# Modulation products in quarters and halves between matmul units, and attention scores issued before the preceding weight transposes

**Profiler page.** The page is one execution under the profiler, slowest core; times in us unless marked ns, Lnnn a source line. Parts: engine busy times, 40 slices in busy tenths (PEclk is TensorE's granted clock), DMA queues, the critical chain, the costliest instruction groups (busy, mean ns, idle before and its releaser), DMA issues.

```text
span 2062.7 us, 33157 instructions; the slowest of 8 cores (2044.8 to 2062.7 us)
## 1 busy us (share of the span) xinstructions
PE 1831.6 (89%) x12355; PEld 976.0 (47%) x12355; DVE 845.1 (41%) x1425; ACT 606.2 (29%) x1263; POOL 351.5 (17%) x482
## 2 busy tenths in 40 slices
PE   0116999989999999999898999999999999999997
PEld 0115666546566545555344444444444444444443
DVE  4004574367778773666588501001010010033067
ACT  3105453255656664666235400000000001000000
POOL 1130221212111014101012032221222211111100
PEclk9999999999999999999999999999999999999999
DMA  9999699778886239542979299875666654986765
GB/s 228 160 145 174 126 122 146 119 96 121 111 121 92 42 42 135 61 66 35 210 213 188 58 145 141 114 103 91 82 82 82 81 72 72 174 162 104 130 192 199
DMA packets 270541, 249.42 MB, mean 121 GB/s; under 512 B 10448, under 2 KB 252592, under 8 KB 265008
## 3 DMA queue, kind: packets, MB, share of 16 engines
q0 software_dynamic: 249216, 167.80, 62.6%
q1 hardware_dynamic: 21168, 79.50, 12.0%
HBM read 391.91 MB, written 23.12 MB: 201 GB/s over the span
## 4 chain that ended last, share of the span: by engine, by line
PE 63%; DVE 13%; DMA 8%; issue 5%; ACT 5%; another core or an unknown queue 4%; POOL 1%; DVEq 1%; ACTq 0%; POOLq 0%; SPq 0%
PE pp_S L1182 14%; PE pp_ps L1182 14%; DMA sb_slot<-w_ada 6%; PE pp_H L1196 6%; PE pp_S L1196 6%; PE pp_ps L730 5%; DVE sb_sS L1843 4%; PE pp_ps L1196 4%; PE pp_ps L734 4%; DVE sb_nmx L1848 3%; ACT sb_P L1240 2%; PE pp_S L734 2%; DMA sb_adaX<-w_ada 2%; PE pp_ps L1097 2%
## 5 line engine op out<-in xcount | busy, mean ns | idle before, releaser
L1182 PE MATMUL pp_S<-sb_h2T,sb_slot 128*128 128x512 bf16 x1408 | 315.8, 383 | 7.4 <-ACT sb_h2T L1240 7.4
L1182 PE MATMUL pp_ps<-sb_h2T,sb_slot 128*128 128x512 bf16 x1408 | 311.1, 379 | 0.0
L1182 PEld LDWEIGHTS pp_S<-sb_h2T,sb_slot 128*128 128x128 bf16 x1408 | 138.4, 99 | 175.7 <-issue 14.1
L1182 PEld LDWEIGHTS pp_ps<-sb_h2T,sb_slot 128*128 128x128 bf16 x1408 | 137.7, 98 | 165.7
L425 POOL DMA_DIRECT2D sb_slot<-w_f x176 | 130.6, 773 | 427.0 <-PE pp_ps L1182 397.8
L747 PE MATMUL pp_H<-sb_c_act,sb_slot 128*128 128x1 bf16 x512 | 14.8, 165 | 152.9 <-DMA sb_slot<-w_ada 152.9
L730 PE MATMUL pp_ps<-sb_hT,sb_half 128*128 128x512 bf16 x592 | 145.8, 394 | 0.0
L1240 ACT ACTIVATE sb_P<-sb_sS,sb_nmx 128x640 bf16<-128x640 f32 x128 | 105.0, 821 | 115.9 <-DVE sb_nmx L1848 115.8
L2058 DVE TENSOR_TENSOR sb_actT<-sb_sgb,pp_S 128x512 bf16<-128x512 f32 x44 | 30.3, 688 | 262.5 <-PE pp_S L1182 262.5
L2058 DVE TENSOR_TENSOR sb_actT<-sb_sgb,pp_ps 128x512 bf16<-128x512 f32 x44 | 30.3, 688 | 258.3 <-PE pp_ps L1182 258.3
L730 PE MATMUL pp_ps<-sb_hT,sb_slot 128*128 128x512 bf16 x528 | 121.4, 386 | 9.5 <-ACT sb_th L1240 5.6
(11 more groups left out here) (212 smaller groups left out, 2535.0 us busy)
## 6 DMA issues: line engine op xcount, KB each, us to landing
sb_slot<-w_f POOLq DMA_DIRECT2D x176, 256.0 KB, 8.5
sb_slot<-w_ada POOLq DMA_DIRECT2D x80, 512.0 KB, 17.5
sb_ringE<-w_f POOLq DMA_DIRECT2D x44, 512.0 KB, 7.3
sb_xb<-xs SPq DMA_DIRECT2D x16, 1024.0 KB, 19.0
sb_slot<-w_in POOLq DMA_DIRECT2D x64, 256.0 KB, 11.6
sb_half<-w_in POOLq DMA_DIRECT2D x64, 256.0 KB, 10.5
sb_slot<-w_o POOLq DMA_DIRECT2D x20, 512.0 KB, 12.9
sb_x1p<-xs SPq DMA_DIRECT2D x8, 1024.0 KB, 13.2
```

The lines of the kernel that those rows point to most:

```text
L1182: mm = pe.matmul(ps[b_ + part], slot16[i][:, kc, part * 256 + c0:part * 256 + c0 + 128], h2T[:, kc, th_ * 512:(th_ + 1) * 512], start=kc = ...
```

**Starting point.**

| | before |
|---|---|
| time, median of 3 runs | 2073.37 us (2072.15 to 2110.72) |
| profiled execution, its own time | 2064.3 us |
| span of its slowest core (core 2) | 2062.7 us (cores 2044.8 to 2062.7) |
| mean granted TensorE clock of the cores | 0.982 to 0.990 |
| TensorE matmul busy | 1831.6 us, 89% |
| VectorE, ScalarE, GpSimd busy | 845.1, 606.2, 351.5 us |
| attention steps, core 2 | about 399 to 779 us of the span |

**Reference program.**

```python
D_MODEL, BATCH, SEQ, CHUNK, N_PAST_CHUNKS = 2048, 4, 2048, 64, 8
# group A: 16 heads of 64; group B: 8 heads of 128; D_FF = 5632

def reference(x, c, w_ada, b_ada, w_in, rel_bias, attn_norm_g, lb_logits, gnorm_g, w_o,
              ln1_g, ln1_b, w_ffn_in, w_ffn_out, ln2_g, ln2_b):
    c_act = jax.nn.silu(c)
    mod = c_act @ w_ada[layer] + b_ada[layer]
    shift1, scale1, gate1, shift2, scale2, gate2 = [m[:, None, :] for m in jnp.split(mod, N_MOD, axis=-1)]
    h = _layernorm(x) * (1.0 + scale1) + shift1
    mix = _token_mixer(h, w_in[layer], ...)   # chunked softmax attention and an HGRN2 recurrence, then @ w_o
    x = _layernorm(ALPHA * x + gate1 * mix, ln1_g[layer], ln1_b[layer])
    h = _layernorm(x) * (1.0 + scale2) + shift2
    x = _layernorm(ALPHA * x + gate2 * _swiglu(h, w_ffn_in[layer], w_ffn_out[layer]), ...)
    return x

# attention, per chunk of 64 frames over its own and the 8 chunks before:
s = jnp.einsum('bthd,bjhd->bhtj', qc, kb).astype(jnp.float32) * scale + bias
p = jax.nn.softmax(s, axis=-1).astype(vb.dtype)
o = jnp.einsum('bhtj,bjhd->bthd', p, vb)
```

**Change tried.** Blocks 8 to 23 are no longer computed in one piece. Blocks 8 to 10 go in quarters (16 matmuls) around I and F or K units, block 11 in halves after its Q units, blocks 12 to 19 in halves within an attention step and at its end, and blocks 20 to 23 in quarters after successive FFN tiles. The accumulators of blocks 8 to 19 get their own PSUM columns in place of a turn in the rotation of the projection units. Most blocks finish later than before, and a block's completion is signalled after its last part. In attention, the first scores of the next step are now issued ahead of the transposes of this step's second pair; blocks 12 to 18 move about one step later. The order of the FFN's modulation loads among its weight loads shifts for blocks 21 to 23.

```diff
-ADA_ATTN = {(0, 1): 12, (0, 4): 13, (0, 7): 14, (1, 2): 15, (1, 5): 16, (2, 0): 17, (2, 3): 18, (3, 4): 19}
-ADA_FFN = {6: 20, 10: 21, 14: 22, 18: 23}
+ADA_ATTN = {(0, 2): 12, (0, 5): 13, (1, 0): 14, (1, 3): 15, (1, 6): 16, (2, 1): 17, (2, 4): 18, (3, 4): 19}
+ADA_FFN = {6: 20, 11: 21, 16: 22, 21: 23}
+def ada_quarter(j, th):
+    for j0, nb in ADA_FFN.items():
+        i = 2 * j + th - (2 * j0 + 1)
+        if 0 <= i < 4:
+            return nb, 4 * i
+    return None
 def attn_units(ga, s):
...
     for gr in range(4):
         put(three, [("F", gr, 0, 0), ("F", gr, 0, 1)] + [("I", gr, T) for T in range(4)])
         put(three, [("F", gr, 1, 0), ("F", gr, 1, 1)] + [("I", gr, T) for T in range(4, 8)])
-        if gr > 0:
-            put(three, [("A", 7 + gr)])
     put(three, [("K", 0, 1, 0), ("K", 0, 1, 1), ("K", 0, 2, 0), ("K", 0, 2, 1)] + [("V", 0, T) for T in range(4, 12)])
     put(three, [("Q", 0, 0, 0), ("Q", 0, 0, 1), ("K", 0, 3, 0), ("K", 0, 3, 1)] + [("V", 0, T) for T in range(12, 16)])
-    put(three, [("Q", 0, 1, 0), ("Q", 0, 1, 1), ("A", 11)])
+    put(three, [("Q", 0, 1, 0), ("Q", 0, 1, 1)])
     for ga in range(4):
         for s in range(8):
             put(two, [u[:-2] for u in attn_units(ga, s) if u[-1] == 16])
-            if (ga, s) in ADA_ATTN:
-                put(two, [("A", ADA_ATTN[ga, s])])
     for n in range(8):
         gr, tg = n // 2, 2 + n % 2
         put(three, [("F", gr, tg, 0), ("F", gr, tg, 1), ("QB", gr, tg, 0), ("QB", gr, tg, 1)])
...
         bank[name] = b
         before[name] = last.get(b)
         last[b] = name
-    for nb in range(20, 24):
-        bank["A", nb] = 5
-        before["A", nb] = ("A", nb - 1) if nb > 20 else None
+    for nb in range(8, 24):
+        bank["A", nb] = 7 if nb < 12 else (4 if nb < 20 else 5)
+        before["A", nb] = ("A", nb - 1) if nb not in (8, 12, 20) else None
     return bank, before
...
         after("wo", 1, 7)
         load_wo(0, 2, "wo", 0, "again")
         for j2 in range(22):
-            if j2 in (4, 6, 8, 10):
-                load_ada(18 + j2 // 2)
+            if j2 == 4:
+                load_ada(20)
             load_f1(j2)
+            if j2 in (6, 8, 11):
+                load_ada({6: 21, 8: 22, 11: 23}[j2])
         for n in range(44):
             nb, g4 = n // 11, n % 11
             if n < 12:
...
                 nb, = arg
                 place, sem = ada_place(nb)
                 once(sem, "A", nb)
-                for j in range(4):
+                if nb == 8 and lo == 0:
+                    pe.wait_ge(a_mod.h, a_mod.at("T1"))
+                for j in range(lo // 4, hi // 4):
                     for kc in range(16):
-                        mm = pe.matmul(bank[:, j:j + 1], place[:, kc, j * 128:(j + 1) * 128], c_act[:, kc:kc + 1], start=kc == 0, stop=kc == 15)
-                pe_unit.inc(mm, *name)
+                        mm = pe.matmul(bank[:, 256 + j:257 + j], place[:, kc, j * 128:(j + 1) * 128], c_act[:, kc:kc + 1], start=kc == 0, stop=kc == 15)
+                if hi == 16:
+                    pe_unit.inc(mm, *name)
                 return
             if kind == "F" and arg[1] < 2:
                 gr, tg, hh = arg
...
             x_tr(T)
         for gr in range(4):
             unit("F", gr, 0, 0)
+            if gr > 1:
+                unit("A", 6 + gr, lo=8, hi=12)
             if gr == 0:
                 x_tr(4)
             unit("F", gr, 0, 1)
+            if gr > 1:
+                unit("A", 6 + gr, lo=12, hi=16)
             if gr == 0:
                 x_tr(5)
             else:
...
             if gr > 0:
                 ln_tr(6 + 2 * gr)
             unit("I", gr, 6)
+            if gr > 0:
+                unit("A", 7 + gr, lo=0, hi=4)
             unit("I", gr, 7)
             if gr > 0:
+                unit("A", 7 + gr, lo=4, hi=8)
                 ln_tr(7 + 2 * gr)
-                unit("A", 7 + gr)
         unit("K", 0, 1, 0)
+        unit("A", 10, lo=8, hi=12)
         unit("K", 0, 1, 1)
+        unit("A", 10, lo=12, hi=16)
         k_tr(3, 0)
         unit("K", 0, 2, 0)
         unit("K", 0, 2, 1)
...
         for T in range(12, 16):
             unit("V", 0, T)
         unit("Q", 0, 1, 0)
+        unit("A", 11, lo=0, hi=8)
         unit("Q", 0, 1, 1)
-        unit("A", 11)
+        unit("A", 11, lo=8, hi=16)
         def before_a(ga, T):
...
                 sem, count = evac(("Q", 0, 1, 1)) if UNIT_BANK[("Q", 0, 1, 1)] == 2 else evac(("Q", 0, 1, 0))
                 pe.wait_ge(sem.h, count)
-                pe.wait_ge(v_ev.h, v_ev.at("A", 11))
                 pe.wait_ge(v_state.h, v_state.at("h", 3, 1))
+            if pair == 1 and (ga, T - 8) in ADA_ATTN:
+                unit("A", ADA_ATTN[ga, T - 8], lo=0, hi=8)
+            elif pair == 0 and was is not None and (was[0], was[1] - 8) in ADA_ATTN:
+                unit("A", ADA_ATTN[was[0], was[1] - 8], lo=8, hi=16)
             off = (T - 8) * 128
             invalid = (12 - T) * 128
...
                 if was is not None:
                     pe.wait_ge(v_on.h, v_on.at("copy", *was))
                 else:
-                    pe.wait_ge(a_mod.h, a_mod.at("T1"))
+                    pe.wait_ge(v_ev.h, v_ev.at("A", 11))
             elif before_a(ga, T) is not None:
                 pe.wait_ge(a_oT.h, a_oT.at("a", *before_a(ga, T)))
             pe.wait_ge(a_pt.h, a_pt.at(ga, T, pair))
...
                 def piece(i):
                     unit(*pieces[i][:-2], lo=pieces[i][-2], hi=pieces[i][-1])
-                scores(ga, T, 0)
+                if was is None:
+                    scores(ga, T, 0)
                 piece(0)
                 if was is not None:
                     p_v(*was, 1)
...
                 piece(2)
                 p_v(ga, T, 0)
                 piece(3)
+                if s < 7 or ga < 3:
+                    scores(*((ga, T + 1) if s < 7 else (ga + 1, 8)), 0)
                 p_tr(ga, T, 1)
                 if was is not None:
                     o_tr(*was)
-                if (ga, s) in ADA_ATTN:
-                    unit("A", ADA_ATTN[ga, s])
         def tr_at(n, p):
...
                 pe_unit.inc(mm, "f1", j, th_, "gu"[part])
             if n_ in after:
                 h2_tr(after[n_])
-            if th_ == 1 and j in ADA_FFN:
-                unit("A", ADA_FFN[j])
-            if (j, th_) == (19, 1):
+            if ada_quarter(j, th_) is not None:
+                nb, lo = ada_quarter(j, th_)
+                unit("A", nb, lo=lo, hi=lo + 4)
+            if (j, th_) == (24, 1):
                 pe.wait_ge(v_ev.h, v_ev.at("A", 23))
                 pe_tr.inc(pe.transpose(ps[5][0:16, 128:256], modfm[:, 80:96], ident_f[:]), "mod3")
...
         h2_copy(7)
         for n_ in range(6, 88):
             silu(n_)
-            if F1[n_] == (20, 0):
+            if F1[n_] == (25, 0):
                 a.wait_ge(pe_tr.h, pe_tr.at("mod3"))
                 a.wait_ge(mod_out[0].h, mod_out[0].at("all"))
                 a_mod.inc(act(modT[0:16, :], ps[5][0:16, 128:256], AF.Copy), "T3")
...
             elif kind == "J":
                 ins = v.tensor_copy(out=isb[:, ga - 8, 512:1024], in_=bank)
             else:
-                ins = v.tensor_tensor(out=modfm[:, 4 * ga:4 * ga + 4], in0=bank[:, 0:4], in1=bada[:, 4 * ga:4 * ga + 4], op=ALU.add)
+                ins = v.tensor_tensor(out=modfm[:, 4 * ga:4 * ga + 4], in0=bank[:, 256:260], in1=bada[:, 4 * ga:4 * ga + 4], op=ALU.add)
             v_ev.inc(ins, *name)
         for T in range(8):
...
             if gr < 3:
                 stats(T + 3)
             ln_b(T + 1)
-            proj("A", 7 + gr)
+            if gr > 1:
+                proj("A", 6 + gr)
             h_chain(gr)
         proj("K", 0, 1, 1)
+        proj("A", 10)
         stats(14)
         stats(15)
         h_tok(3, 0)
...
         def add_max(ga, T, pair):
             v.wait_ge(pe_s.h, pe_s.at(ga, T, pair))
+            was = before_a(ga, T)
+            if pair == 0 and was is not None and (was[0], was[1] - 8) in ADA_ATTN:
+                proj("A", ADA_ATTN[was[0], was[1] - 8])
             for h in (2 * pair, 2 * pair + 1):
                 v.wait_ge(btab_in[ga % 2][h].h, btab_in[ga % 2][h].at(ga))
             if pair == 1:
...
                 if was is not None:
                     o_scale(*was)
                 proj(*ends[-1])
-                if (ga, s) in ADA_ATTN:
-                    proj("A", ADA_ATTN[ga, s])
         v.wait_ge(v_ev.h, v_ev.at("A", 19))
         v_mod.inc(v.tensor_scalar(out=modfm[:, 64:80], in0=modfm[:, 64:80], scalar1=1.0, scalar2=None, op0=ALU.add), "sc2")
...
         h2_d(7)
         for n_ in range(5, 88):
             f1_mul(n_)
-            if F1[n_][1] == 1 and F1[n_][0] in ADA_FFN:
-                proj("A", ADA_FFN[F1[n_][0]])
+            if F1[n_][1] == 0 and F1[n_][0] - 2 in ADA_FFN:
+                proj("A", ADA_FFN[F1[n_][0] - 2])
         v.wait_ge(g2_in.h, g2_in.at("row"))
         for nb in range(4):
```

**After the run.** The edit saved 0.62% of the run time.

The change makes the kernel slightly faster: the ratio of its time to the time of before is 0.9938, 95% interval 0.9915 to 0.9961. In time that is about 13 us (8 to 18), inside the forecast range. The medians, 2063.82 us beside 2075.04 us for the kernel before, are of seven runs each and include one execution each in a slower state (2114.55 and 2110.72 us), which the ratio leaves out. The slowest core of the profiled execution (core 1) spans 2063.1 us, the fastest (core 7) 2033.8 us.

The account below looks back on a forecast made before the run. TensorE was taken to bound attention and its surrounding projections, losing only short waits and half-clock stretches. The terms 11 + 7.5 + 5 - 5 = 18.5 us off 2073 gave about 2055 us, range 2042 to 2069 us.

Parts of the forecast that it names:

- The scores' gain: Attention steps: the next step's scores fill 32 waits of the second pair's transposes for exp, about 11 us off.
- Block 12's wait: Attention's second step: wanted one step later with its load issued as before, wait and clock loss vanish, about 7.5 us off.
- The other half-clock stretches: Clock dips behind other blocks, such as block 11: split blocks spare three or four of them, about 5 us off.
- The history stage: Block 10's first quarter, wanted earlier, waits for a load issued no earlier: 4 us charged, plus 1 us for block 9.
- The FFN: FFN stage: its blocks start where they did, so nothing changes there.

**Why the prediction was right, and where it was not.**

The prediction, about 18 us off to 2055 us with a range of 2042 to 2069 us, held the time: the kernel ran at 0.9938 of the time before (0.9915 to 0.9961), about 13 us less. Its main reason was right. Its account of the loads was too hopeful in both places where it spoke of them, and part of the agreement is luck: what it missed at block 12 was in part made up by a gain of the scores that was larger than forecast.

The main cause of the measured outcome is the order of the scores. In each of 32 attention steps TensorE had stood for up to 0.6 us between the transposes of two heads, waiting for the second head's exp, 11.3 us together. The next step's scores, 0.69 us of matmuls that need nothing from that exp, now run in the gap. With this edit alone, and every modulation block whole and in its old place, the kernel ran at 0.9936 (0.9921 to 0.9951), all of the gain. The split of the modulation blocks without it ran at 1.0005 (0.997 to 1.004). It gained in attention and lost in the history stage.

**The scores' gain, forecast at 11 us.** The mechanism was right, and so was the size of the wait itself: 11.3 us before, 0.3 us with the scores alone. What the forecast left out is that other time goes with the wait: with the scores alone attention fell from 376.7 to 360.2 us on the mean of the cores, 16.5 us, of which idle time is 10.6 us and clock 3.6 us. The kernel's time fell by 13.2 us (10 to 16), so a part of the 16.5 us may be a difference between the two traced executions. The prediction had put the end of the half-clock stretches in attention down to the split alone, but each part alone removes much of it: the clock loss in attention went from 7.1 to 3.5 us with the scores alone and whole blocks, and to 1.4 us with the split alone. What these share cannot be claimed twice: with both it was 2.7 us.

**Block 12's wait, forecast to vanish with its clock loss, 7.5 us.** This step failed. The prediction took the block to be wanted a whole step later, some 11 us. But the block stood at its step's end before, and its first half now stands in the middle of the next step, ahead of the second pair's scores: on the mean of the cores it was wanted 22.8 us after the stage's first scores before and 25.6 us after them with the change, and its load was issued 0.9 us later. So the move was worth about 2 us. Among four kernels that ran on one chip it was enough: the wait was 2.6 us at the old place (only the scores moved) and 0.7, 0.3 and 0.2 us at the new one in three kernels that differ only at blocks 8 to 10. In the trace of the change the wait was 3.6 us on the mean of the cores, as before (3.4 us), because cores 0 and 1 waited 8.9 and 7.6 us: there the load took 32 and 31 us from issue to landing, on the other cores 23 to 27 us. The delay in the history stage is not the cause, since the kernel that computes whole blocks early had it too and waited 0.3 us. Why two cores' loads took so long stays open.

**The other half-clock stretches, forecast at 5 us.** About right: over the four stages the clock loss fell by 8.7 us (23.6 to 14.9), 3.1 of them in the history stage, where the forecast had 3.2 us at block 12 and 5 us elsewhere. That a whole block costs clock there is shown best by two kernels on one chip that differ only in whether blocks 8 to 10 are cut. With blocks 8 to 10 whole at their old place, the stage lost 7.8 us to the clock and took 228.7 us. With quarters begun at the same place it lost 2.9 us and took 223.8 us.

**The history stage, charged with 5 us.** The prediction saw the right thing: block 10's first quarter comes ahead of the last I unit and waits for a load that is no earlier. It charged 4 us there and 1 us for block 9. Measured were 6.91 and 12.09 us of waits on one core, 14.6 us together on the mean of the cores, so that the stage's idle time rose by 8.6 us. The gain in clock hid 3.1 us of that, and the stage grew by 5.6 us on the mean of the cores, by about 10 us on four of them (from 229 to 240 us), while two cores with short waits got 4 to 7 us shorter. So the net charge of 5 us came out right on the mean although the waits were undercharged. The prediction left out two things. Block 9 had no wait before, but on the core read its load had landed only 0.5 us before it was needed. And the issue order closes a loop: the wait for block 9 holds the last I unit, the next loads wait for that unit, and so the DMA engines stood empty for some 8 us; the first wait gave the second load no time. The traces show this loop, but no run has the early first quarter without it. The loss is caused by the early first quarter: with the whole block computed at that place, and the next load issued early, 13.4 us of waits remained and the kernel ran at 0.9934. With the same four quarters begun only behind the group's last transposes, the waits were 0.7 us at most, the history stage 223.8 us, and the kernel 0.9876 (0.9856 to 0.9895), twice the gain of the change.

**The FFN, forecast to be untouched.** The prediction said that its blocks start where they did. That holds for block 20 alone; blocks 21, 22 and 23 start one, two and three pairs of FFN tiles later. It cost nothing: the first FFN product took 627.9 us before and 626.7 us after.

**The sum.** By the stages, 13.9 us off in attention, 5.6 us on in the history stage and about nothing behind it make 8.3 us off on the mean of the cores. The time is that of the slowest core over many executions, and its 13 us also hold what the cores differ in. The stages explain the direction and the terms; they do not add up to the last microsecond. The forecast of 18 us was about 5 us too high, and the one term that came to nothing is block 12's wait, 4.3 us of it.

**What to carry to other kernels.**

Where an engine waits briefly and often for a neighbour in the middle of a group, look for work whose inputs are long there and whose output buffer is free, and put just enough of it ahead of the wait; here 0.69 us of it removed 32 waits of at most 0.6 us. A piece of work that waits for one whole load is not made cheaper by being cut unless its first part stands no earlier than the whole did, since the first part carries the full wait. And before moving such a part forward, follow what its wait would hold back: if units behind it release the next loads, the wait for one load gives the following one no time. When a piece of work is moved to give its load more time, count the distance in us from the load's issue and not in steps: here "one step later" was 2.8 us.

**What the runs showed of the hardware that was not expected.**

How readily the clock fell behind a modulation block, and how little was needed to prevent it, was not expected. Before, a whole block (64 matmuls, 1.74 us, 27 ns each) in the history stage, behind about 1.8 us of short waits, was followed by a fall of the clock that cost about 1.7 us (core 2, block 8: 0.85 and 0.72 in two stretches of 4 us), and the same 64 matmuls in quarters of 0.54 us between full units mostly were not: 7.8 us against 2.9 us of loss in the history stage. In attention the fall came behind whole blocks with the 0.37 us waits for exp nearby (on core 4 around blocks 13, 16 and 19; behind block 13 it was 0.82, 0.50 and 0.83 in three stretches of 2 us), and no longer there when only those waits were gone. Why block 16 and not block 14, with the same neighbours, was followed by a fall is not shown by any row.

The Trainium skill, page "TensorE: Matmul & The Clock Gate", section "What's actually happening", says that the gate has only two levels and goes by how busy the engine has been recently. The traces agree in that the lowest stretches lie at 0.50 and the others at 1.00, with values between only where a stretch holds a transition. The Trainium skill, page "TensorE: Matmul & The Clock Gate", section "Wait — 56ns, not 53.3ns?", gives about 25 ns as the least distance between the starts of small matmuls; the 27 ns here agree.
